# Another order of the gathered expert steps in a mixture-of-experts layer

**Profiler page.** How to read it: one execution, slowest core, us unless ns; L and a number is a source line. 1 busy time by engine, 2 the same in 40 slices (tenths; PEclk the granted TensorE clock), 3 DMA queues, 4 the chain that set the end, 5 groups by cost and what they waited for, 6 DMA issues and landing times.

```text
span 755.2 us, 11084 instructions
## 1 busy us (share of the span) xinstructions
PE 645.0 (85%) x3977; PEld 364.5 (48%) x3977; DVE 293.2 (39%) x867; ACT 142.4 (19%) x236; POOL 73.1 (10%) x109
## 2 busy tenths in 40 slices
PE   4589998697999999994799699999669999499852
PEld 3357775475973444541345254454325445155342
DVE  2429946234541333351434144343304433123343
ACT  3131113103421221210112022122102212012202
POOL 4000311901010010010000010001001001000000
PEclk9899999699799999996999899999969999799967
DMA  8999553944966999999999799999979999999702
GB/s 279 406 409 391 222 223 130 394 169 154 384 271 251 421 419 419 419 421 419 399 419 419 314 412 417 420 420 418 420 322 414 416 420 419 420 418 421 280 2 62
DMA packets 48239, 261.60 MB, mean 346 GB/s; under 512 B 6615, under 2 KB 10319, under 8 KB 23335
## 3 DMA queue, kind: packets, MB, share of 16 engines
q1 hardware_dynamic: 42082, 249.87, 81.9%
q0 software_dynamic: 5616, 10.42, 3.7%
q10 hardware_dynamic: 485, 0.57, 0.2%
HBM read 263.42 MB, written 4.12 MB: 354 GB/s over the span
## 4 chain that ended last, share of the span: by engine, by line
PE 67%; DMA 23%; DVE 3%; SPq 3%; ACT 1%; issue 1%; POOL 1%; DVEq 0%; ACTq 0%
PE gu_ps L1653 26%; DMA gu_w<-in_w_up 18%; PE y_ps L1686 9%; DMA w_in_sb<-in_w_in 5%; PE bank L1586 3%; PE y_ps L1458 3%; PE gu_ps L1458 3%; PE bank L1587 3%; PE bank L1458 3%; PE gu_ps L1575 2%; PE bank L1400 2%; PE gu_ps L1400 2%; PE y_ps L1400 2%; PE gu_ps L1604 1%; PE gu_ps L1525 1%
## 5 line engine op out<-in xcount | busy, mean ns | idle before, releaser
L1653 PE MATMUL gu_ps<-gu_w,xg 128*32 128x512 f32 (+2 forms) x1312 | 223.0, 627 | 46.7 <-DMA gu_w<-in_w_up 46.2
L1653 PEld LDWEIGHTS gu_ps<-gu_w,xg 128*32 128x32 f32 (+2 forms) x1312 | 72.9, 128 | 194.1 <-issue 194.1
L1686 PE MATMUL y_ps<-d_w,hidT 128*32 128x512 f32 (+2 forms) x656 | 109.4, 596 | 0.5 <-ACT hidT L801 0.5
L1138 DVE TENSOR_TENSOR hidg<-silg,gu_ps 128x256 f32<-128x256 f32 x30 | 18.6, 618 | 206.8 <-ACT silg L799 206.8
L1586 PE MATMUL bank<-scat,y_lo 128*128 128x288 f32 x240 | 77.2, 340 | 2.6 <-DVE y_lo L1220 2.6
L672 POOL DMA_INDIRECT x_rows<-h_rows,slot_i x30 | 32.1, 1070 | 449.9 <-DVE slot_v L1205 445.9
L1299 DVE TENSOR_TENSOR acc<-bank,acc 128x288 f32<-128x288 f32 x120 | 54.9, 457 | 36.8 <-PE bank L1587 33.0
L1587 PE MATMUL bank<-scat,y_hi 128*128 128x288 f32 x240 | 68.1, 299 | 0.0
L1220 DVE SCALAR_TENSOR_TENSOR y_lo<-y_ps,slot_v,y_hi 128x1024 fp32r<-128x1024 f32 x30 | 38.5, 1284 | 56.2 <-ACT y_hi L809 56.2
L809 ACT ACTIVATE y_hi<-y_ps,slot_v 128x1024 fp32r<-128x1024 f32 x30 | 33.4, 1114 | 129.0 <-PE y_ps L1686 129.0
L1686 PEld LDWEIGHTS y_ps<-d_w,hidT 128*32 128x32 f32 (+2 forms) x656 | 32.4, 122 | 52.0 <-issue 51.0
(11 more groups left out here) (335 smaller groups left out, 588.8 us busy)
## 6 DMA issues: line engine op xcount, KB each, us to landing
gu_w<-in_w_gate SPq DMA_DIRECT2D x64, 1024.0 KB, 14.5
gu_w<-in_w_up SPq DMA_DIRECT2D x64, 1024.0 KB, 17.2
d_w<-in_w_down SPq DMA_DIRECT2D x64, 1024.0 KB, 17.6
ada<-in_w_ada SPq DMA_DIRECT2D x6, 4096.0 KB, 20.9
w_in_sb<-in_w_in SPq DMA_DIRECT2D x1, 4608.0 KB, 30.8
w_out_sb<-in_w_out SPq DMA_DIRECT2D x1, 4096.0 KB, 16.0
w_in_sb<-in_w_in SPq DMA_DIRECT2D x1, 3072.0 KB, 37.6
x_keep<-xT SPq DMA_DIRECT2D x1, 1152.0 KB, 6.0
```

What stands on the lines that cost most here:

```text
L1653: ins = nc.tensor.matmul(gu_ps[rows_of_part[t], 0, :], tokens_of(step, t, k), gu_w[part.slot][:, :, k, :], start=(k == 0), stop=(k == C - 1))
L1686: ins = nc.tensor.matmul(y_ps[rows_of_part[t], cols], hidT[:, f, rows_of_part[t]], d_w[part.slot][:, f, cols], start=(f == 0), stop=(f == ...
```

**Old kernel.**

| what | value |
|---|---|
| median of 3 runs | 756.2 us (755.86 to 757.89) |
| the profiled execution | 756.94 us, span 755.2 us |
| TensorE matmul busy | 645.0 us, 85% |
| weight transfer queue (q1) | 249.87 MB, 81.9% of 16 engines' span |
| HBM read | 263.42 MB |
| chain: DMA | 23% of the span |
| chain: TensorE gate/up products (L1653) | 26% |
| chain: waits for an up matrix | 18% |

**Reference program.**

```python
gates = zeros((t, 64)).at[rows, idx].set(wts)          # idx: 8 experts per token
def expert_step(acc, ew):
    wg, wu, wd, g = ew                                 # (1024,256), (1024,256), (256,1024), (t,)
    hid = silu(x @ wg) * (x @ wu)
    return acc + g[:, None] * (hid @ wd), None
routed, _ = scan(expert_step, zeros_like(x), (w_gate, w_up, w_down, gates.T))
y = rms_norm(x + g_f * (routed + shared))
```

**Change tried.** The string that orders the 27 steps is another permutation of the same seven T, seven N, seven Q and six W. Each kind still draws its parts from the same list in the same order, and every engine's program follows `plan_steps`.

```diff
-ORDER = "NNQWNQNTTQWTTNTNTQWWQNTQWWQ"
+ORDER = "NNQWTQWTQWWNTTTTNQTNQNNQWWQ"
```

**Forecast.** Weight transfers were taken to bound the kernel during the steps; closing two holes in the load stream, worth 4.4 and 4.1 us, gave -8.5 us. Forecast 747.5 us, range 744 to 751.5; faster 0.93, within 0.3% 0.05, slower 0.02.

**After the run.** The edit saved 0.6% of the run time.

The median of 8 runs is 752.08 us (749.28 to 753.5), and that of the kernel before beside them 756.0 us. The ratio is 0.994, 95% interval 0.9923 to 0.9958, which is 3.2 to 5.8 us. Faster was forecast and is right; the median lies 0.6 us above the range, and 3.9 us stand against the 8.7 forecast.

A forecast was written before the change was run, and what follows sets the result against it.

The forecast's parts named there:

- The bound: During the 30 steps weight transfers bound the kernel: load queue served in order at 417 to 420 GB/s, TensorE idle 46.2 us.
- the tail: End of the steps, W W Q with the same loads in both orders: stays; TensorE needs 45.1 us, as the queue does.
- the holes: Low transfer rates at 424 to 434 and 547 to 566 us, from experts kept long in slots; both close, -8.5 us.
- the first hole: Load stream at 424 to 434 us, loads after step 12: 233 GB/s, closing it worth 4.4 us.
- the price of a hole: Each dip's length times its lost share of full rate, taken as time won: 4.4 and 4.1 us, together 8.5 us.
- The strongest counter-case: Early T and Q delay TensorE's start, new slot waits open an equal hole, slower clock costs 2 us: 758 us; slower 0.02.
- the 6 us that the forecast had found: Queue walked through the new plan: each slot free at least 6 us before its turn, so both holes close.

**Why the prediction had the mechanism and missed the size.**

**The bound was named rightly.** The transfers of expert weights set the pace of the steps: the weight queue moves 417 to 420 GB/s and the last step still begins when its last up matrix lands (693.08 us, 698.95 us before). TensorE stood idle only 1.1 us for it, and 0.2 us before: as the forecast said of the tail, its own work since the long wait at step 26 takes about as long as the transfers. At step 26 too the slowest engine decides: its up matrix landed 5.5 us earlier (648.2 against 653.7 us), with the signals 8.8 us apart in place of 3.9.

**The cause of the holes was named rightly.** The forecast was that experts kept in their slots for many steps leave four of six slots to turn over, so that the load queue finds none free behind a Q step. The new order closed both holes, from 233 to 418 and from 329 to 419 GB/s. With the old order of kinds and the stay of two experts cut from ten and eight steps to two and one, both all but closed (332 to 409 and 369 to 420 GB/s; 749.7 us against 756.4 us). With the new order and the stay of two experts made eleven and ten steps, a hole of 6.2 us opened. One detail was off: the forecast put both holes down to the experts held over steps 11 to 21 and 14 to 22. At the first hole, behind step 12, the second of these was not loaded yet, and the slots held were those of steps 10 to 13 and 11 to 21.

**The step that failed is the price of a hole.** The sum took the lost rate, 4.4 + 4.1 = 8.5 us, for lost time, as if the load queue were one server. It is 16 engines. A load lands when the slowest has done its part, and in a hole the engines that are ahead idle while those behind finish. By the 16 completion signals of the last down matrix, closing the holes brought the mean engine 9.8 us forward and the slowest only 5.9 us (0.8 us of both is an earlier start of the steps), while first and last signal moved from 5.8 to 12.2 us apart. So the term that was priced at 8.5 us measured about 5 us in the steps. Its stretches were also a little narrow: cut wider, at 415 to 440 and 530 to 570 us, the two holes lost 10.0 us of rate, of which the new order lost 1.3 us again elsewhere. **The main cause of the outcome is this: the two holes had cost the average DMA engine 9 to 10 us but the slowest one only about 5 us, and the kernel waits for the slowest.**

The pause of the slowest can be read from the trace of before alone, as the time from its last signal ahead of a hole to its signal for the next load, less the 2.5 us that a load takes at full rate (the signals don't name their engine, so the last one is taken as the slowest engine's): 438.1 - 433.8 - 2.5 = 1.8 us and 569.9 - 564.2 - 2.5 = 3.2 us, together 5.0 us. The slowest engine's gain was 5.9 - 0.8 = 5.1 us. The mean engine paused 5.2 + 4.8 = 10.0 us. With one drain of the queue added to the new order the slowest paused 4.3 us and the mean one 8.1 us; the last landing came 3.8 us later and the time was 755.0 us in place of 751.6 us. With two experts kept long in the new order the pauses were 2.5 and 6.4 us, and the last landing came 1.9 us later.

The Trainium skill, in "DMA: Bandwidth & Descriptors", section "Why a DMA increments its semaphore by 16 and not by 1", says that a DMA runs on up to 16 engines that finish independently and that only the full count means the data has landed. The traces agree: the signals of one load come 0.5 to 12.3 us apart.

**The tail was forecast as unchanged, and is.** Both orders end on the same steps. From the last step's start to the end of the span the traces have 56.2 us before, 54.4 and 57.0 us for the new order. The difference is not the change's; by it the first pair of traces, 7.7 us apart, would have seemed to confirm the 8.5 us.

**The strongest counter-case did not come.** It was a time of 758 us: it had the new early T and Q open a hole elsewhere and a slower clock cost 2 us. The stretches read from 246 to 690 us run at 414 GB/s or more, and each load was issued at least 5.8 us before the slowest engine was done with the loads ahead of it, near the 6 us that the forecast had found. The granted clock is below full speed in stretches with long waits in both orders (a mean of 0.90 of 2.4 GHz in 570 to 690 us against 0.96 before, and 0.96 against 0.66 in 547 to 566 us); the waits moved, they did not grow (42.3 against 46.2 us).

**The range** of 744 to 751.5 us ended 0.6 us too low, since no case of the forecast had a hole that is worth about half its size. Measured twice, the ratio was 0.994 and 0.9918; both intervals hold a gain of about 5 us (3.2 to 5.8 us and 4.0 to 8.4 us), and neither holds 8.5.

**What to carry to other kernels.**

Don't price a dip in the transfer rate by its area alone. Where completion signals are recorded, read the pause of the slowest engine in it; in the six holes measured so here that pause was 1.8 to 4.3 us, a third to three quarters of what the mean engine lost. In this kernel, two of six weight slots held at once, one or both of them over eight to eleven steps, opened holes in the stream; with the experts of the long stays used up within one or two steps those holes closed or all but closed; so look at how long slots are kept before you look at the order of the work. And where a stream never runs dry, expect the landing of a load to spread among the engines, and read the last signal, not the mean rate. All of this was measured on one kernel.

**What the runs showed of the hardware that was not expected.**

- The 16 shares of one load of 1 MB land 0.5 us apart just behind a break in the stream and 12 us apart after some 400 us without a full break, at a nearly unchanged total of 414 to 420 GB/s. The lag repeats from run to run: 12.2 us at the last down matrix in both traces of the new order.
- Gathers by index feed it: with plain copies in their place, 1 MB more in all, the spread of the last down matrix was 7.6 us in place of 12.2, and 2.1 in place of 5.8. The other part is unexplained. The Trainium skill, in "DMA: Bandwidth & Descriptors", section "Latency and other measured facts", has two engines of the 16 usually slower than the rest in traces; no run here tells which engine lags, so this stays open.
- A whole drain of the queue cost the last load 3.8 us, though the rate that was lost adds up to 8.5 us.
